# Sixteen merge-gate units of the first dense block moved in between the S5 groups

**Profiler page.** How to read it: one execution, slowest core, us unless ns; L and a number is a source line. 1 busy time by engine, 2 the same in 40 slices (tenths; PEclk the granted TensorE clock), 3 DMA queues, 4 the chain that set the end, 5 groups by cost and what they waited for, 6 DMA issues and landing times.

```text
span 2104.8 us, 50279 instructions; the slowest of 8 cores (2092.8 to 2104.8 us)
## 1 busy us (share of the span) xinstructions
PE 1933.8 (92%) x17221; PEld 1064.5 (51%) x17458; DVE 1040.8 (49%) x1873; ACT 1500.1 (71%) x1930; POOL 384.8 (18%) x478
## 2 busy tenths in 40 slices
PE   6799988898869999999999999999999999999997
PEld 1455544443435555555555555555555566444443
DVE  5476777767736666666311332233124223564564
ACT  2355445465649999999999999999999998222232
POOL 2232432423212333232100010001000100101111
PEclk9899999999979999999999999999999999999999
DMA  9957678435485888775533242425423632312320
GB/s 251 217 139 204 197 197 258 166 128 183 116 255 165 207 199 212 190 214 150 138 78 93 74 137 73 129 73 143 136 74 88 195 88 77 130 61 61 121 80 40
DMA packets 157971, 301.92 MB, mean 143 GB/s; under 512 B 24744, under 2 KB 90696, under 8 KB 154504
## 3 DMA queue, kind: packets, MB, share of 16 engines
q0 software_dynamic: 52512, 156.43, 26.4%
q1 hardware_dynamic: 104352, 140.12, 23.5%
q10 hardware_dynamic: 864, 2.15, 0.4%
HBM read 227.12 MB, written 85.20 MB: 148 GB/s over the span
## 4 chain that ended last, share of the span: by engine, by line
PE 57%; ACT 6%; issue 4%; DVE 3%; DMA 0%; POOL 0%; DVEq 0%; SPq 0%; ACTq 0%; POOLq 0%
PE a_S L1513 21%; PE a_O L1536 11%; PE z_pf L1636 9%; ACT a_pT L1697 5%; PE z_pf L1622 3%; PE z_pf L1607 3%; PE a_S L1636 2%; PE a_S L1607 2%; PE a_S L1622 1%; PE a_O L1636 1%; PE z_pf L1566 1%; PE a_O L1607 1%; PE a_O L1622 1%; PE a_S L1517 1%; DVE z_x L1830 1%
## 5 line engine op out<-in xcount | busy, mean ns | idle before, releaser
L1697 ACT ACTIVATE a_pT<-a_S 128x1024 bf16<-128x1024 f32 x1056 | 1047.1, 1027 | 56.4 <-PE a_O L1536 21.2
L1513 PE MATMUL a_S<-a_Q,a_K 70*128 70x512 bf16 (+3 forms) x2304 | 643.4, 364 | 49.4 <-ACT a_pT L1697 25.9
L1536 PEld LDWEIGHTS a_O<-a_V,a_pT 128*128 128x128 bf16 x8448 | 395.9, 98 | 224.2 <-issue 10.6
L1536 PE MATMUL a_O<-a_V,a_pT 128*128 128x65 bf16 x8448 | 433.3, 194 | 0.0
L1513 PEld LDWEIGHTS a_S<-a_Q,a_K 70*128 70x128 bf16 x2304 | 196.3, 97 | 265.5 <-issue 130.8
L660 PE MATMUL p_pf<-p_hT,wu 128*128 128x512 bf16 x497 | 126.1, 408 | 31.5 <-DVE p_Q L819 13.8
L1802 DVE SCALAR_TENSOR_TENSOR z_t<-z_th,z_pf 128x512 f32<-128x512 bf16 x77 | 52.9, 687 | 205.8 <-PE z_pf L1622 169.4
L483 POOL TENSOR_SCALAR p_hn<-p_x,p_rstd 128x1024 bf16<-128x1024 f32 x32 | 103.0, 3218 | 199.8 <-DVE p_rstd L835 199.4
L634 PE MATMUL p_pf<-wv,p_hT 128*128 128x512 bf16 x492 | 119.1, 382 | 5.7 <-DVE p_V L818 2.4
L1441 POOL TENSOR_SCALAR z_rstd<-z_ss 128x4 f32<-128x4 f32 (+1 forms) x11 | 2.1, 191 | 640.5 <-ACT z_junk L1669 345.4
L660 PE MATMUL p_pf<-p_hT,wk 128*128 128x512 bf16 x496 | 117.2, 386 | 0.8
(11 more groups left out here) (333 smaller groups left out, 2892.7 us busy)
## 6 DMA issues: line engine op xcount, KB each, us to landing
a_K<-K_d SPq DMA_DIRECT2D x288, 140.0 KB
a_V<-V_d SPq DMA_DIRECT2D x288, 130.0 KB
p_x<-x POOLq DMA_DIRECT2D x56, 512.0 KB, 6.5
z_x<-x POOLq DMA_DIRECT2D x32, 512.0 KB, 7.2
out<-z_x POOLq DMA_DIRECT2D x32, 512.0 KB, 4.8
M_d<-s_M SPq DMA_DIRECT2D x32, 320.0 KB, 4.7
z_mg<-M_d POOLq DMA_DIRECT2D x32, 320.0 KB, 3.8
V_d<-p_V POOLq DMA_DIRECT2D x16, 520.0 KB, 7.7
```

What stands on the lines that cost most here:

```text
L1513: mm = pe.matmul(S[a % 2][:, c0:c0 + nq * 128], lhsT=k_t[:, k0:k0 + 128], rhs=q_t[:, i0 * 128:(i0 + nq) * 128], start=(j == 0), stop=(not ...
L1536: mm = pe.matmul(o3[:, i0 + t, :], lhsT=pT[a % 4][:, c0:c0 + 128], rhs=v_t[:, kt - 8 * c, :], start=new, stop=ends)
L1697: act.activation(out=pT[a % 4][:], in_=S[a % 2][:], func=AF.Exp).then_inc(s_exp, 1)
```

**Timings so far.**

- time, median of 2 runs: 2109.19 us (2108.19 to 2110.19)
- profiled execution, own time: 2106.55 us
- its span, slowest core: 2104.8 us (cores 2092.8 to 2104.8)
- granted clock, mean of each core: 0.978 to 0.982
- PE / ACT / DVE / POOL busy: 92% / 71% / 49% / 18%
- chain that ended last: PE 57%, ACT 6%, issue 4%, DVE 3%

**Computes.**

```python
h = rmsnorm(x, g_norm) * (1 + scale) + shift
q, k, v, f_logit, z_a, u, z_b, g_a, g_b = split(h @ w_in)
y_a = forgetting_attention(q, k, v, log_sigmoid(f_logit + b_f)) * silu(z_a)   # causal, 8 heads of 64
y_b = gelu(s5_ssm(u, ...))                    # 32 groups of 16 channels
y_b = y_b * sigmoid(y_b @ w_glu + b_glu) * silu(z_b)
merged = sigmoid(g_a) * (y_a @ w_up_a) + sigmoid(g_b) * (y_b @ w_up_b)
out = rmsnorm(x + gate * (merged @ w_out), g_final)
```

**Modification.** Sixteen gate units of block 0 (`ga` and `gb`, fc 0 to 7) are placed one by one into S5 groups 4 to 19, between the first three and the last four matmuls of the output product, which are now two units, `Ya` and `Y`. Their tanh goes into the memory of the output weights `wo`, where it stays until the up-projections read it. `wo` is loaded after the last of them, in four pieces. The rate of all units until the last S5 group is 0.33 (before: 0.22). The `Y` matmuls start 6 slots after the scan is due. The first `glu` unit comes 26 slots or more after the last `Y`, and the `o` units of block 0 come after the `zb` units of block 1. The evacuation of the S5 output is a step of its own, and the arguments, tanh and store of a group come later. The weight loads are cut and ordered anew, the gate weights first.

```diff
-RATE_5, RATE_B = 0.22, 0.42
+NPRE = 16
+X_LAG = 6
+RATE_5, RATE_B = 0.33, 0.42
...
+    pre = [("ga" if i // 4 % 2 == 0 else "gb", b, 4 * (i // 8) + i % 4) for b in range(2) for i in range(16)][:NPRE]
+    W.pre = {key: i for i, key in enumerate(pre)}
     for g in range(32):
-        order += [("S", g), ("W", g), ("Y", g)]
+        order += [("S", g), ("W", g), ("Ya", g)]
+        if 4 <= g < 4 + NPRE:
+            order.append(pre[g - 4])
+        order.append(("Y", g))
...
-        if b >= 1:
+        if b >= 2:
             order += [("o", b - 1, t, fh) for t in range(4) for fh in range(2)]
...
+        if b == 1:
+            order += [("o", 0, t, fh) for t in range(4) for fh in range(2)]
...
-                    order += [("ga", b, fc), ("gb", b, fc)]
+                    order += [k for k in (("ga", b, fc), ("gb", b, fc)) if k not in W.pre]
...
-        return (RATE_5 if kind in ("S", "W", "Y") else RATE_B) if s <= W.NSLOT else 0.95
+        return (RATE_5 if kind in ("S", "W", "Ya", "Y") or W.S5 else RATE_B) if s <= W.NSLOT else 0.95
...
-        bank = n % 2 if not late else min(range(8), key=lambda i: (due[on_bank[i]] if on_bank[i] else -1, i))
+        bank = min(range(8 if late else 2), key=lambda i: (due[on_bank[i]] if on_bank[i] else -1, i))
+        if kind == "Y":
+            bank = W.bank["Ya", key[1]]
+            ready = max(slot, due["x", key[1]] + X_LAG)
...
-            ready = max(ready, W.end["za", key[1], 3] + 1)
+            ready = max(ready, W.end["za", key[1], 3] + 1, W.end["Y", 31] + 26 if key[1] == 0 else 0)
...
-            if kind == "Y" and i == 3 and due["x", key[1]] + 3 > slot:
-                slot, credit = due["x", key[1]] + 3, 0.0
...
-            dve.append((e + 1, 2, ("arg", key[1])))
-            act.append((e + 4, 0, ("s5", key[1])))
-            dve.append((e + 7, 0, ("yo", key[1])))
+            dve.append((e + 1, 0, ("ev", key[1])))
+            dve.append((e + 3, 3, ("arg", key[1])))
+            act.append((e + 9, 0, ("s5", key[1])))
+            dve.append((e + 11, 3, ("yo", key[1])))
...
+        wo_g = wo[:].rearrange("p k n -> p (k n)").rearrange("p (k n) -> p k n", k=16)
...
+                if i in (0, 1):
+                    pool.dma_start(out=hTb[0][:, 4 * i:4 * i + 4, :], in_=K.hT_d[NCH - 1][:, 4 * i:4 * i + 4, :]).then_inc(s_h[0], 16)
+                elif i in (2, 3):
+                    gate_in(wga, C_GA, 0, i - 2, s_wga)
+                elif i in (4, 5):
+                    gate_in(wgb, C_GB, 0, i - 4, s_wgb)
+                elif i in (7, 8):
+                    gate_in(wga, C_GA, 1, i - 7, s_wga)
+                elif i in (10, 11):
+                    gate_in(wgb, C_GB, 1, i - 10, s_wgb)
...
-                elif i == 12:
-                    pool.dma_start(out=wo[:], in_=K.wo_d).then_inc(s_wo, 16)
...
+                    if b == 0 and NPRE > 0:
+                        pool.wait_ge(s_dve, dn["ub", 0, 7])
+                        for k, key in enumerate((None, ("za", 1, 1), ("za", 1, 3), ("zb", 1, 1))):
+                            if key:
+                                pool.wait_ge(s_pf, pf[key])
+                            pool.dma_start(out=wo[:, 2 * k:2 * k + 2, :], in_=K.wo_d[:, 2 * k:2 * k + 2, :]).then_inc(s_wo, 16)
...
+                if key in W.pre:
+                    return act.activation(out=gate_home(key), in_=p, func=AF.Tanh, scale=0.5)
```

More of the change, by code:

```diff
@@ L1112, in attn_tiles @@
     return tiles
-DVE_OPS = {"h": 2, "T": 1, "t1": 1, "t2": 1, "x": 4, "arg": 4, "yo": 1, "za": 2, "zb": 3, "ua": 1, "ub": 2, "o": 1, "fin": 1, "sq": 1}
+DVE_OPS = {"h": 2, "T": 1, "t1": 1, "t2": 1, "x": 4, "arg": 3, "yo": 1, "za": 2, "zb": 3, "ua": 1, "ub": 2, "o": 1, "fin": 1, "sq": 1, "ev": 1}
 def plan():
@@ L1138, in plan @@
                 order += [("glu", b, fc), ("zb", b, fc)]
+        if b == 1:
+            order += [("o", 0, t, fh) for t in range(4) for fh in range(2)]
+        if b < NCH:
             for fc in range(9):
                 if fc < 8:
-                    order += [("ga", b, fc), ("gb", b, fc)]
+                    order += [k for k in (("ga", b, fc), ("gb", b, fc)) if k not in W.pre]
                 if fc > 0:
                     order += [("ua", b, fc - 1), ("ub", b, fc - 1)]
-    size = {"S": (4, 0.11), "W": (4, 0.11), "Y": (7, 0.11), "T": (8, 0.06), "glu": (4, 0.22), "ua": (4, 0.22), "ub": (4, 0.22)}
+    size = {"S": (4, 0.11), "W": (4, 0.11), "Ya": (3, 0.11), "Y": (4, 0.11), "T": (8, 0.06), "glu": (4, 0.22), "ua": (4, 0.22), "ub": (4, 0.22)}
     dve, act = [], []
@@ L1152, in plan @@
     W.sq_dve = set()
+    W.S5 = True
     slot, credit = 4, 0.0
@@ L1158, in rate @@
     def rate(s, kind):
-        return (RATE_5 if kind in ("S", "W", "Y") else RATE_B) if s <= W.NSLOT else 0.95
-    n = 0
+        return (RATE_5 if kind in ("S", "W", "Ya", "Y") or W.S5 else RATE_B) if s <= W.NSLOT else 0.95
     while pending or turned:
@@ L1167, in plan @@
         key = pending.pop(0)
+        W.S5 = ("Y", 31) in pending or key == ("Y", 31)
         kind = key[0]
@@ L1174, in plan @@
         late = slot > W.NSLOT + 1
-        bank = n % 2 if not late else min(range(8), key=lambda i: (due[on_bank[i]] if on_bank[i] else -1, i))
-        n += 1
-        ready = slot
-        if on_bank[bank] is not None:
+        bank = min(range(8 if late else 2), key=lambda i: (due[on_bank[i]] if on_bank[i] else -1, i))
+        if kind == "Y":
+            bank = W.bank["Ya", key[1]]
+            ready = max(slot, due["x", key[1]] + X_LAG)
+        else:
+            ready = slot
+        if kind != "Y" and on_bank[bank] is not None:
             ready = max(ready, due[on_bank[bank]])
@@ L1213, in plan @@
             if kind == "W":
-                due["x", key[1]] = e + 2
-                dve.append((e + 2, 2, ("x", key[1])))
+                due["x", key[1]] = e + 1
+                dve.append((e + 1, 2, ("x", key[1])))
+        elif kind == "Ya":
+            due[key] = 10 ** 6
         elif kind == "Y":
             due[key] = e + 1
-            dve.append((e + 1, 2, ("arg", key[1])))
-            act.append((e + 4, 0, ("s5", key[1])))
-            dve.append((e + 7, 0, ("yo", key[1])))
+            dve.append((e + 1, 0, ("ev", key[1])))
+            dve.append((e + 3, 3, ("arg", key[1])))
+            act.append((e + 9, 0, ("s5", key[1])))
+            dve.append((e + 11, 3, ("yo", key[1])))
         elif kind == "T":
@@ L1342, in stage2 @@
         s_wz = K.sem("z_wz")
-        s_wg = K.sem("z_wg")
+        s_wga = K.sem("z_wga")
+        s_wgb = K.sem("z_wgb")
         s_wu = K.sem("z_wu")
@@ L1366, in stage2, with gate_home @@
         turned_at = {next(i for i, (g, h, c) in enumerate(chunks) if g == o and chunk_first[i] >= first[8 * o] + (64 if o < NCH - 1 else 25)) for o in range(1, NCH)}
+        def gate_home(key):
+            i = W.pre[key]
+            return wo_g[:, i, :]
         def sp_prog():
@@ L1400, in late_in, with part, gate_in @@
             def late_in(i):
[L1402 to L1409, removed]
-                    weight(wgl[:], K.w_glu, s_wz)
[L1411 to L1417, removed]
+                def part(sem, dst, src, n):
+                    k = slice(4 * n, 4 * n + 4)
+                    pool.dma_start(out=dst[:, k, :], in_=src.rearrange("(kc p) n -> p kc n", p=128)[:, k, :]).then_inc(sem, 16)
+                def gate_in(wt, col, q, n, sem):
+                    part(sem, wt[:, :, 512 * q:512 * q + 512], K.w_in[:, col + 512 * q:col + 512 * q + 512], n)
+                if i in (0, 1):
[8 more added lines that the diff above has]
+                    gate_in(wgb, C_GB, 1, i - 10, s_wgb)
+                elif i in (16, 17):
+                    part(s_wz, wza, K.w_in[:, C_ZA:C_ZA + 512], i - 16)
+                elif i in (19, 20):
+                    part(s_wz, wzb, K.w_in[:, C_ZB:C_ZB + 512], i - 19)
+                elif i == 22:
+                    weight(wgl[:], K.w_glu, s_wz)
+                elif i == 25:
                     weight(wub[:], K.w_up_b, s_wu)
-                elif i == 12:
-                    pool.dma_start(out=wo[:], in_=K.wo_d).then_inc(s_wo, 16)
             def x_in(b, t):
@@ L1449, in pool_prog @@
             s5_in(1)
+            late_in(0)
+            late_in(1)
             pool.dma_start(out=gfin[:], in_=K.gfin_rep).then_inc(s_gf, 16)
-            for g in range(2, 34):
+            for g in range(2, 35):
                 if g < 32:
                     s5_in(g)
-                if g % 2 == 0:
-                    late_in(g // 2)
-                if g == 32:
+                    late_in(g)
+                if g == 33:
                     pool.wait_ge(s_yst, 16)
                     pool.dma_start(out=yaT[:], in_=K.yaT_d[0]).then_inc(s_ya, 16)
-                pool.wait_ge(s_dve, dn["yo", g - 2])
-                pool.dma_start(out=K.y_d[:, (g - 2) * 16:(g - 1) * 16, :], in_=yo[g % 2]).then_inc(s_y5[g % 2], 16)
+                    weight(wua[:], K.w_up_a, s_wu)
+                if g >= 3:
```

(43 more changed lines are left out.)

**Predicted.** It took ScalarE to bound the S5 stretch and TensorE the part after. From 2109 us it added 9.5 for tanh and 3 for lost overlap, and took off 13 coming back later: 2109 us, range 2098 to 2122.

**Effect.** Slower: a run takes 1.1% more time than it did.

The kernel with the change takes 2132.39 us (2132.22 to 2132.57, 2 runs) against 2109.19 us: ratio 1.011, 95% interval 1.0067 to 1.0153. It is slower by about 23 us.

The account below looks back on a forecast made before the run.

Parts of the forecast that it names:

- 3 us for lost overlap: S5 stretch: 3 us added because groups with a gate need about 11.2 us of TensorE in 12.5.
- 11.2 us in 12.5: S5 groups with a gate: TensorE needs about 11.2 us of work in 12.5 us.
- a group still takes 11 slots: S5 stretch: 347 exponentials in about 31.5 groups; 6 slots of lag after the scan replace the slower rate.
- ScalarE sets the pace of the S5 stretch: S5 stretch before: ScalarE busy 355.9 of 360 us, idle 12.0 us at most, TensorE waiting for it before the scores.
- the term for 16 tanh: S5 stretch: 16 gate tanh of 0.592 us come onto the full ScalarE, adding 9.5 us.
- What comes back later: Behind the S5 stretch: 28 us of matmuls leave, 15 us are wasted in slots without dense work, leaving 13 us.
- 28 us of gate matmuls: TensorE-bound part behind the S5 stretch: 16 units of 8 matmuls at about 0.219 us leave it, 28 us.
- 44 such slots: Behind the S5 stretch: some 44 slots get no dense work, wasting 15 us of TensorE.
- 0.33 us a slot: Slots without dense work: TensorE wastes about 0.33 us each, attention taking 0.70 us of a 1.03 us slot.
- 1.027 us of ScalarE work per slot: Behind the S5 stretch: 1.118 us per slot against 1.027 us of ScalarE work, so TensorE sets the pace.
- The output-weight pieces: Late load of the output weights: the pieces have some 13 slots to land, priced at nothing.
- The slower side: S5 stretch: gates delay scores and operand loads, 0.25 us in 176 slots, 44 us, 2153 us; slower by over 2% 0.04.

**Why the prediction missed.**

The S5 stretch is the time from the first exponential to the first `za` matmul behind the last S5 group, median over the cores. Main cause of the 23 us: it grew by 37.7 us (376.4 to 414.1), where the prediction had 12.5, and the part behind it gave back 16.1. In the stretch the faster pace costs 18.6 us and the gate units 23.9, while the rest of the change saves 4.8; most of the loss shows as ScalarE waiting for a late TensorE (on one core its idle time rose from 12.0 to 33.9 us), and 16.6 us of it hang on where three steps stand in the queues.

- **The step that failed: the sum has 3 us for lost overlap, and nothing for the faster pace.** The 3 us came from adding up TensorE's work in a group with a gate (11.2 us in 12.5) and finding that it fits. The faster pace was taken as free, since a group still takes 11 slots. With the gate units taken out and the rate and the lag put back as before (2 small matmuls a slot, not 3) the stretch was 371.6 us, under the 376.4 of before. The faster pace alone made it 390.2, and the gates made it 414.1: 23.9 us, of which the prediction priced 12.5.
- **What a sum of work leaves out: the order in the queues.** With all work kept, and the argument steps, the S5 tanh and the store step of each group placed 2, 1 and 1 slots later, the stretch was 397.5 us (kernel 1.0026 of before instead of 1.011). Of these 16.6 us, 9.7 go with the argument steps alone, which held up the read of the PSUM bank that the gate unit needs; the tanh and the store step are the other 6.9. Without gates the three shifts gave 10.6 us. So the parts do not simply add up.
- **"ScalarE sets the pace of the S5 stretch": right before, wrong after.** It was idle for 12 us in 360 before. With the change it was idle for 33.9 us in 395, behind a late TensorE. So the term for 16 tanh, 9.5 us, was right as work (9.6 us in the trace) and too high as a price: with the tanh cut to 8 columns, which takes away 6.7 us of that work, the stretch fell by 3.3 us only.
- **"A group still takes 11 slots": right.** The plan's stretch has 360 slots against 359; nearly all was lost in longer slots. The 180 slots in which the gates stand took 215.6 us instead of 186.3, 13.2 us for eleven slots instead of 11.4. The 12.5 us that the prediction allowed for such a group fits neither these rows nor its own sum: 1.1 us over 11.4 in 16 groups would be 18 us, not 12.5.
- **What comes back later: right in kind, slightly low.** The prediction took 28 us of gate matmuls out of the part that TensorE bounds and 15 us off for slots that stay without dense work while the second block's attention finishes. That leaves 13 us. Measured: 16.1 us between the first `za` and the end. In the six further kernels that part took 1091.2 to 1093.4 us with the moved gates and 1106.8 to 1107.3 us without, so it is the gates, by 14 to 16 us. The prediction counted 44 such slots; the plan has 33 (the first block ends at slot 450, not 440), which by its own 0.33 us a slot leaves 17 us. Its 1.027 us of ScalarE work per slot behind the stretch is misread: ScalarE was busy for 502.3 of 530 us there, 1.060 per slot. TensorE still bounds that part, and the sum does not use the figure.
- **The output-weight pieces, priced at nothing: no wait was seen.** On core 2 from 1100 to 1300 us TensorE waits for no transfer, and the first output projection of block 0 starts at 1197.0 us with no idle time ahead of it.
- **The slower side: right direction, wrong cause in part.** The prediction's strongest way to a slower time was that gate units delay scores and operand loads, by 0.25 us in each of 176 slots, 44 us. The waits were late scores. The operand loads did not matter: no wait for a transfer stands in the S5 stretch of core 2, and the DMA share from 700 to 900 us fell from 0.82 and 0.83 to 0.63 and 0.67. And 13.8 us of the 37.7 came without any gate.
- **Open.** With the three steps later the stretch is 397.5 us with gates and 379.6 without. Of these 17.9 us, 16.8 lie in the slots with gates, about 1.0 us a group. The tanh work is some 3 us by the cut above, and a wait of `S` and `W` for a gate's tanh (6.8 us on core 2) is in the trace. The share of TensorE's own work in the full slots was not taken apart, and the gates were not run at the slower pace.

**What to carry to other kernels.**

When work is filled into an engine's slack beside a chain that has just two buffers, do not stop at the sum of the work: list, for each PSUM bank the new unit takes over, who must read it out first and what stands ahead of that read in the reader's queue. A step without a deadline (here the argument steps) must not stand ahead of a read that frees a bank. Spread small matmuls evenly: the same S5 work at 3 a slot with empty slots between took 18.6 us more than at 2 a slot. And where there is a burst, put a step of the pacing engine under it, not in the slot ahead; in the groups without a gate this was worth 0.4 us each, together with a later store step.

**What was not expected of the hardware.**

- The price of a gap on ScalarE is more than the gap: 347 exponentials of 1022 ns were busy for 336.5 us with 9.7 us of gaps before them (0.970 each), 345 of 1023 ns for 342.2 us with 32.8 us of gaps (0.992 each).
- With S5 groups at the pace of before and no gates, what is left of the change (a separate evacuation, later steps, the order of the loads) made the stretch 4.8 us shorter, and the kernel 0.9967 of before (0.9954 to 0.998), though the expectation was no gain. Which of the three does it was not tested.
